# A hybrid decoder step: the projection stage in three passes over rounded high and low parts, its four heads written out

### Which function is being tuned?

```python
h = _rmsnorm(x, norm1_w) * (1.0 + sc1[:, None]) + sh1[:, None]
b_gate, c_gate, h_conv, q, k, v, g, z, u_a, u_b = _split_cols(h @ w_in)
pre = c_gate * h_conv                       # then a causal convolution of width 3
y_a = (b_gate * conv) @ w_out_conv
log_a = jax.nn.log_sigmoid(z @ w_gk + b_gk) / 16
o, S = _gla_chunked(q * DK_HEAD ** -0.5, k, v, log_a, gla_state)   # 4 heads, chunks of 64
y_b = (_rmsnorm(o, gla_norm_w) * jax.nn.silu(g)) @ w_out_gla
merged = jax.nn.sigmoid(u_a) * y_a + jax.nn.sigmoid(u_b) * y_b
x = x + g1 * (merged @ w_o)
...                                         # second norm, 64 experts, top 8, shared expert, last norm
```

### What was edited?

- Stage 1 writes the normalised activations over x itself (`xT`), after a wait for the store of x (`xT_out`), and then splits them: 8 ACT copies to `h_hi`, 8 DVE subtractions to `h_lo`. Both stay for stages 2 and 3.
- Stage 2 multiplies in three passes: 72 matrix instructions a block, 216 for v in place of 72. Every block of weights (49: z with 128 columns instead of 16, and 12 a head) is loaded alone into one of two buffers (`raw`), split by ACT and DVE, and kept in one of three places (`wx_hi`, `wx_lo`).
- The loop over the heads is written out. The norm of a head comes after q of the next. Attention steps come after every 14th matrix instruction, and DVE's convolution work and splits are handed out one after each step.
- `yc` and `og` hold one head only; `hT` is reused for q, k, the gates and the output.
- Stage 3 no longer splits `hT`, and reads the convolution result back without a wait. Rounding: products of the projection leave out low x low.

```diff
-        norm = Norm(g, "n1", 0, xT, g.hT, sq, rst)
+        norm = Norm(g, "n1", 0, xT, xT, sq, rst)
...
-            norm.dve(dve)
+            norm.dve(dve, (xT_out, 16))
...
+            act.wait_ge(norm.sample2, 1)
+            for k in range(KD):
+                act.wait_ge(norm.prompt, k + 1)
+                nc.scalar.activation(g.hx[0][:, k * T:(k + 1) * T], xT[:, k, :], ACT.Copy).then_inc(x_hi, 1)
...
+            for k in range(KD):
+                dve.wait_ge(x_hi, k + 1)
+                nc.vector.tensor_tensor(g.hx[1][:, k * T:(k + 1) * T], xT[:, k, :], g.hx[0][:, k * T:(k + 1) * T].bitcast(F32),
+                                        ALU.subtract).then_inc(x_lo, 1)
...
+NPROD = 72
+GLA_GAP = 14
...
+    order = [("z", 0)]
+    for h in range(HEADS):
+        order += [("gk", h), ("q", h)] + ([("norm", h - 1)] if h else [])
+        order += [(x, h) for x in ("k", "g0", "g1", "C0", "H0", "B0", "C1", "H1", "B1")]
+    order += [("norm", HEADS - 1)]
...
+            def weights(i):
+                if i >= 2:
+                    sp.wait_ge(w_lo, i - 1)
+                sp.dma_start(raw[i % 2][:], w_in[:, :, w_col(i):w_col(i) + P]).then_inc(raw_in[i % 2], 16)
...
+                k, rest = divmod(m, 3 * len(PIECES))
+                term, i = divmod(rest, len(PIECES))
+                wx, hx = ((0, 0), (0, 1), (1, 0))[term]
+                s, n = PIECES[i]
+                return nc.tensor.matmul(acc[:, i, 0:n], whl[wx][:, w, k, :], g.hx[hx][:, k * T + s:k * T + s + n],
+                                        start=(k == 0 and term == 0), stop=(k == KD - 1 and term == 2))
...
-            with pe.Fori(0, HEADS) as h:
...
+                product("q", h, wi(h, "q"))
+                if h:
+                    norm(h - 1)
+                for name in ("k", "g0", "g1"):
+                    product(name, h, wi(h, name))
...
+            for i in range(3):
+                split(i)
...
+            for h in range(HEADS):
+                if h:
+                    dve.wait_ge(s_out, 32 * h)
+                V.memset(S[:, 0, :], 0.0).then_inc(s_reset, 1)
...
-                sp.wait_ge(x_lo, 2 * q + 2)
                 sp.dma_start(g.hT[:, 2 * q:2 * q + 2, :], g.yc_d[2 * q:2 * q + 2].rearrange("k p t -> p k t")).then_inc(yc_in[q], 16)
...
             for k in range(KD):
-                split(hx, 0, k)
-            for k in range(KD):
-                split(bx, 1, k)
+                split(bx, 0, k)
             weights(1, 0)
```

More of the change, by code:

```diff
@@ L178, in build @@
             g.lastT = sm("lastT", [P, KD, 18])
[L179 to L183, removed]
+            with ExitStack() as split:
+                g.hx = [maker(split)(f"h_{x}", [P, KD * T + TS], F32R) for x in ("hi", "lo")]
                 stage1(g)
                 stage2(g)
-            stage3(g)
+                stage3(g)
             g.h2T = sm("h2T", [P, KD, T])
@@ L277, in stage1 @@
         xT = sb("xT", [P, KD, T])
+        slab = [sb(f"slab{i}", [P, KD, SW]) for i in range(2)]
         csig = sb("csig", [P, (NB + 1) * KD])
@@ L463, in head_order @@
     steps += [("score", NT), ("sample", 0), ("sample", 1), ("sample", 2), ("sample", 3)]
-    events, n = [], 0
+    due = {0: ["pads"], 1: ["h_mul", "tap0", "tap1", "tap2"], 2: ["b_mul"]}
+    events, n, later = [], 0, []
     for b in range(6):
-        for m in range(KD * len(PIECES)):
+        for m in range(NPROD):
             events.append(("mm", b, m))
-            if m % 4 == 3 and n < len(steps):
+            if (b * NPROD + m) % GLA_GAP == GLA_GAP - 1 and n < len(steps):
                 events.append(("gla", n, steps[n]))
                 n += 1
+                if later:
+                    events.append(later.pop(0))
         events.append(("block", b, None))
+        later += [(what, b // 3, b) for what in due[b % 3]] + [("split", b, None)]
     assert n == len(steps)
-    return events, len(steps)
+    return events + later, len(steps)
 def stage2(g):
@@ L565, in _ @@
             pool.wait_ge(zero_ready, 1)
[L566 to L578, removed]
@@ L580, in _ @@
             pool.wait_ge(y_zero, 16 * HEADS)
+            pool.wait_ge(yc_out, 16 * HEADS)
+            pool.wait_ge(s_out, 32 * HEADS)
+            pool.wait_ge(og_out, 16 * HEADS)
         @blk.sync
         def _(sp):
[L584 to L603, removed]
@@ L714, in _, with product, norm @@
+            def product(name, h, i):
+                acc = claim(name, h)
+                pe.wait_ge(w_lo, i + 1)
+                for m in range(NPROD):
+                    mm = piece(acc, (i + 2) % NSLOTS, m)
+                mm.then_inc(prod, 1)
+            def norm(h):
+                acc = claim("norm", h)
                 for e in range(2):
@@ new lines, in squares, with root @@
+            def squares(h):
+                act.wait_ge(o_copied, (h + 1) * NTT)
+                if h:
+                    act.wait_ge(og_done, h)
+                for e in range(2):
+                    A(sq[e], oT[:, e, :], ACT.Square).then_inc(osq_ready, 1)
+            def root(h):
+                product_done(act, "norm", h)
+                n = at["norm", h]
+                for d, s in zip(flat2(rt), slot2(g.acc[n % 2])):
+                    x = A(d, s, ACT.Sqrt, scale=1.0 / DV, bias=g.eps[:])
+                x.then_inc(free[n % 2], 1)
@@ new lines, in _ @@
+            for i in range(3):
+                split(i)
+            for h in range(HEADS):
+                if h:
+                    squares(h - 1)
+                product_done(act, "gk", h)
+                n = at["gk", h]
+                if h:
+                    slot_free(act, "B1", h - 1)
+                for d, s in zip(flat2(t2[:, 0:T]), slot2(g.acc[n % 2])):
+                    x = A(d, s, ACT.Identity, bias=g.vec[:, V_BGK + h:V_BGK + h + 1])
+                x.then_inc(free[n % 2], 1)
+                slot_free(act, "gk", h)
+                ch.step(A(t1[:, 0:T], t2[:, 0:T], ACT.Abs))
+                ch.step(A(t1[:, 0:T], t1[:, 0:T], ACT.Exp, scale=-1.0))
+                A(t1[:, 0:T], t1[:, 0:T], ACT.Ln, bias=1.0).then_inc(gate_lin, 1)
+                if h == 0:
+                    split(wi(h, "g0"))
@@ L918, in _ @@
-                assert ch.n == ch.per, (ch.n, ch.per)
+                        i.then_inc(free[n % 2], 1)
+            finish(HEADS - 1)
 def stage3(g):
```

567 lines of the change are left out of this document (325 added, 242 removed).

### What did one profiled run look like?

How to read it: one execution, slowest core, us unless ns; L and a number is a source line. 1 busy time by engine, 2 the same in 40 slices (tenths; PEclk the granted TensorE clock), 3 DMA queues, 4 the chain that set the end, 5 groups by cost and what they waited for, 6 DMA issues and landing times. The chain is left out here.

```text
span 3074.3 us, 39394 instructions
## 1 busy us (share of the span) xinstructions
PE 2641.6 (86%) x12012; PEld 2023.1 (66%) x12013; DVE 1311.5 (43%) x1657; ACT 913.9 (30%) x1021; POOL 324.1 (11%) x293
## 2 busy tenths in 40 slices
PE   8779999989999976999999684899999899999700
PEld 2247657657657646999998552687777777887600
DVE  1211131131131233122231852766777776657368
ACT  0210020020010003222121300665676666556300
POOL 0000000000000000000000036111111111111055
PEclk9989999989989987999999797899999999999855
DMA  7541051042133103123121302998999998869388
GB/s 267 179 165 42 21 188 41 21 153 68 31 103 106 21 30 115 41 57 84 43 76 50 118 3 87 334 327 286 318 347 355 354 324 314 301 230 325 114 315 286
DMA packets 331513, 510.05 MB, mean 166 GB/s; under 512 B 15324, under 2 KB 259398, under 8 KB 331448
## 3 DMA queue, kind: packets, MB, share of 16 engines
q1 hardware_dynamic: 279256, 323.34, 33.0%
q0 software_dynamic: 38080, 134.41, 11.8%
q10 hardware_dynamic: 14112, 51.39, 4.6%
HBM read 391.47 MB, written 117.62 MB: 166 GB/s over the span
## 5 line engine op out<-in xcount | busy, mean ns | idle before, releaser
L620 PE MATMUL acc<-hT,slab 128*128 128x384 f32 (+1 forms) x1920 | 633.8, 484 | 11.1 <-DMA slab<-w_in 11.1
L620 PEld LDWEIGHTS acc<-hT,slab 128*128 128x128 f32 x1920 | 365.3, 196 | 242.9 <-issue 46.3
L1799 DVE TENSOR_TENSOR wgul<-raw,wguh 128x1536 fp32r<-128x1536 f32 (+1 forms) x192 | 296.2, 1578 | 93.5 <-ACT wguh L1723 91.3
L1723 ACT ACTIVATE wguh<-raw 128x1536 fp32r<-128x1536 f32 (+1 forms) x192 | 244.1, 1336 | 94.7 <-issue 57.8
L1624 POOL DMA_INDIRECT xg<-h_d,idx x98 | 143.3, 1462 | 815.0 <-PE acc L1645 804.2
L1650 PE MATMUL side<-wguh,xe1l 128*128 x392 | 162.7, 415 | 12.7 <-issue 11.2
L1650 PE MATMUL side<-wguh,xe0l 128*128 x392 | 164.9, 421 | 7.4 <-DVE wgul L1799 7.4
L765 ACT ACTIVATE oT<-side 128x256 f32<-128x256 f32 (+1 forms) x36 | 13.4, 371 | 501.4 <-PE side L682 455.9
L1806 DVE TENSOR_TENSOR wdl<-rawd,wdh 128x2048 fp32r<-128x2048 f32 x64 | 146.5, 2290 | 28.1 <-ACT wdh L1729 26.8
L1651 PE MATMUL side<-wgul,xe0h 128*128 x392 | 155.9, 398 | 0.0
L1652 PE MATMUL side<-wguh,xe0h 128*128 x392 | 155.9, 398 | 0.0
(11 more groups left out here) (323 smaller groups left out, 4454.7 us busy)
## 6 DMA issues: line engine op xcount, KB each, us to landing
raw<-we_gate SPq DMA_DIRECT2D x64, 1024.0 KB, 6.7
raw<-we_up SPq DMA_DIRECT2D x64, 1024.0 KB, 10.8
rawd<-we_down SPq DMA_DIRECT2D x64, 1024.0 KB, 6.8
y_d<-ys ACTq DMA_DIRECT2D x98, 512.0 KB, 4.9
y_d<-zero POOLq DMA_DIRECT2D x4, 8192.0 KB, 27.1
slab<-w_ada SPq DMA_DIRECT2D x16, 1536.0 KB, 7.5
slab<-w_in SPq DMA_DIRECT2D x48, 512.0 KB, 10.9
wr<-w_in SPq DMA_DIRECT2D x16, 512.0 KB, 6.9
```

The source lines that it names most:

```text
L620: return nc.tensor.matmul(g.acc[slot][:, i, 0:n], w[:, k, col:col + P], g.hT[:, k, s:s + n], start=(k == 0), stop=(k == KD - 1))
L1723: A(wgu[0][:, p, lo:hi, :], raw[p][:, lo:hi, :], ACT.Copy).then_inc(gu_hi, 1)
L1799: V.tensor_tensor(wgu[1][:, p, lo:hi, :], raw[p][:, lo:hi, :], wgu[0][:, p, lo:hi, :].bitcast(F32), ALU.subtract).then_inc(gu_lo, 1)
```

### How fast was the old version?

| | |
|---|---|
| Three runs | 3079.89, 3070.54, 3072.86 us; median 3072.86 |
| Profiled execution: its span, the only time the profile gives of it | 3074.3 us |
| TensorE busy | 2641.6 us, 86% of the span |
| DVE / ACT / POOL busy | 43% / 30% / 11% |
| TensorE granted clock, mean | 0.927 of full speed |
| Stage 1 | 0 to 149 us |
| Stage 2 | 149 to 1158.7 us |
| Stage 3 | 1158.7 to about 1700 us |

### What was expected?

Stage 2 was taken to last as long as TensorE's matrix instructions plus the seams between heads. Terms of +18.2 - 62.4 - 40.7 - 20 - 15.2 - 9.5 = -129.6 gave a 2945 us span, 2944 beside the median; range 2908 to 2978.

### Did it help?

The kernel now needs 4.6% less time.

| | before | after |
|---|---|---|
| Median of the runs of the comparison | 3075.38 us | 2928.45 us (2923.64 to 2929.28, 4 runs) |
| Ratio | 1 | 0.9535, 95% interval 0.9516 to 0.9553 |
| Profiled span | 3074.3 | 2921.9 |
| TensorE's mean granted clock | 0.927 | 0.928 |

The forecast was 2944, its range 2908 to 2978. Against the span the sum said -129.6; the trace has -152.4. The profiled execution of after was the fastest of its four: its time was 2923.64 beside a median of 2928.45, so some 5 of the 23 us between the sum and the trace are this choice of execution.

What follows compares the result with a forecast made beforehand.

Steps and rivals of the forecast that it cites:

- up to the first q: Stage 1 and first products: waits for x's store and z's split weights start q at 206.7, 18.2 us more.
- six blocks and steps, 4 heads: Blocks between attention steps: 14.6 us falls to 12.0 each, steps unchanged; 62.4 us less over four heads.
- q, k, g0, g1: These blocks of each head: 244 us in all becomes 203, cold starts included; 40.7 us less.
- v: The v product of each head: 216 instructions of 256 columns, 31.4 us becomes 26.4; 20 us less in all.
- seams and the last norm: Between heads: 60 us becomes 44.4, with k waiting 7.5 us a seam for stored states; 15.2 us less.
- stage 3, to its third block: Start of stage 3: first block waits for weights alone, second starts without a cold start; 9.5 us less.
- rival B: In v, weight loads stand open instead of being hidden: 26 us more, 2970; chance 10%.
- Rival D: In the heads, written-out code starves TensorE of instructions: 260 us against 130 saved, 3204; chance 3%.
- E: In stage 2, passes don't keep stage 3's pace among float32 steps: only 6.5 us less; chance 1%.
- C: Inside heads, attention steps wait for DVE behind its long pieces: 29 us more, 2973; chance 8%.
- Rival A: At the seams, no wait, as states land sooner or the norm runs late: 31 us less, 2913; chance 16%.
- The steps are the same instructions and keep their cost.: Attention steps between blocks in stage 2: their cost was taken as unchanged, so no saving was counted.

Runs made afterwards that it cites:

- e2: Changed kernel with z copied ahead of DVE's third split, that of k's weights: 2915.70 us, ratio 0.9488 to the kernel before.
- e8: Changed kernel with the store of x issued behind the 12th slab of w_ada instead of the 16th: 2915.74 us, ratio 0.9491 to the kernel before.
- e5: Kernel before with its loop over heads written out on five engines, nothing else: 3040.59 us, ratio 0.9887 to the kernel before.
- e4: Changed kernel with stage 2's projection in float32, 24 instructions a block over the high parts alone: 3055.37 us, ratio 0.9944 to the kernel before.
- e1: Changed kernel with DVE's wait for stored states and clearing of S moved behind q's multiply and g1's split: 2898.24 us, ratio 0.9428.
- a0: The changed kernel run again unedited: 2928.72 us, ratio 0.9537 to the kernel before.
- e10: Changed kernel with the state wait moved, z copied before the third split and x stored behind the 12th slab: 2877.56 us, ratio 0.9369.

### Why the prediction came out 23 us short

Against the medians it was 16 short; the 23 are against the profiled execution. Term by term, from the span. A head's middle part runs from its first transpose to the end of B1; a seam from there to k, less q.

| | forecast | trace |
|---|---|---|
| up to the first q | +18.2 | +18.8 |
| six blocks and steps, 4 heads | -62.4 | -76.2 |
| q, k, g0, g1 | -40.7 | -42.8 |
| v | -20 | -21.6 |
| seams and the last norm | -15.2 | -18.7 |
| stage 3, to its third block | -9.5 | -12.8 |

The terms of the trace sum to -153.3; what follows gives back 0.9.

**Right.** The block (12.00); v, where 26.4 was taken between 26.4 and 33.0 and 25.9 came, so rival B falls; the causes of the cost at the start (the store, the splits of z, the copy of z behind the third split), of which e2 and e8 price the last and the first at 13 each; the wait at the seams, its cause and its place. Rival D falls: no issue wait inside a head, and e5 shows that written-out code is worth 30 us by itself. E falls with e4. C did not come as the kernel stands.

**Right by luck, in two places.** The first q came 0.5 us from its forecast because two errors cancelled. The first weights took 6.9 us, not 11.2, so that z started at 179.85 and not at 185.2. The weights of the third split, asked for 5.4 sooner in turn, took 19.7 us (179.82 to 199.5) and not 15.3. Rival A's price, 31, is near e1's 30.5, but it was 22.5 of waits and 8.4 of cold starts; the traces have 19.4 of waits and 5.5 between k and v, and the rest came from elsewhere.

**Wrong: "The steps are the same instructions and keep their cost."** 14 of the 23 are here (11 in a0). Take the middle parts of four heads, less 24 blocks at 14.6 (float32) or 12.0 (passes). The last column is the time in them at the lower clock, from the granted clock of each part:

| | four middle parts | steps alone | at the lower clock |
|---|---|---|---|
| before | 521.4 | 171.0 | 34.1 |
| e5, before, written out | 515.6 | 165.2 | 27.3 |
| e4, changed, in float32 | 509.6 | 159.2 | 27.3 |
| after | 445.2 | 157.2 | 27.3 |
| a0 | 448.3 | 160.3 | 34.1 |

Steps among three-pass blocks cost what they cost among float32 blocks (157 and 160 against 159), so the saving is no work of the passes. Two waits went. Those for `scm` in the earlier trace rows were 5.1 in before, 2.6 in e5 and none in e4 and after. Those of the transposes for `kendT` were 3.1 in before and e5 and are 0.5 in e4 and after. Together that is 7.7. The clock is the second cause: in before, heads 1 and 3 spent 20.5 us more at the lower level than heads 0 and 2 and were 9.8 longer, so a microsecond there cost some 0.48. By that price (an estimate) the clock gave 3.3 in after and nothing in a0, which is the whole difference between the two. Some 3 us stay open in both, 2 of them between e4 and after, where an error of 0.08 in the 14.6 of a float32 block would be enough. Writing the heads out took half of the `scm` waits and the 3.3 of the clock; the rest of both waits went with the other parts of the change, and which part did it wasn't tried. Windows of head 1 before, then of after (the column ahead of the last two is the granted clock):

```profile
570.00:580.00 10.00, 10.00 (x32) 6.24 (x32) 1.07 (x3) 0.38 (x1) 0.00 (x0) 0.84 0.00 0
610.00:620.00 10.00, 10.00 (x47) 8.13 (x45) 0.00 (x0) 0.00 (x0) 0.00 (x0) 0.70 0.00 0
620.00:630.00 10.00, 10.00 (x27) 5.61 (x27) 2.08 (x5) 0.28 (x1) 0.00 (x0) 0.78 0.00 0
```

```profile
570.00:580.00 10.00, 10.00 (x52) 8.77 (x51) 0.49 (x2) 1.34 (x2) 0.00 (x0) 0.72 0.00 0
580.00:590.00 10.00, 10.00 (x42) 8.52 (x41) 4.36 (x12) 0.00 (x0) 0.00 (x0) 0.76 0.00 0
```

TensorE is busy all through, and still drops to the lower level for some microseconds. What it did before it fell in head 1 of after, where the granted clock is 1.00 in 570 to 574.4 and 0.50 in 574.5 to 584.7:

```profile
571.91 1.95 PE L734 MATMUL side<-hT,s 128*128 128x8 f32 x16
573.80 0.43 PE L730 MATMUL side<-scm,v 64*128 64x64 f32 x2
574.16 3.31 PE L734 MATMUL side<-hT,s 128*128 128x8 f32 x16
577.40 2.07 PE L738 MATMUL side<-v,km 64*128 64x256 f32 x4
```

These are the state products of the sample tokens: 32 matrix instructions of 8 columns, which show as 3.9 us of busy time at the higher clock. Each head of before and of after has them, and each has a fall within 3 us of the start of the second batch. Heads 1 and 3 of before have a second dip (569.7 and 1051.0), right behind the wait of 1.3 for `scm`. Heads 0 and 2 have the same wait and no such dip; e5, with the wait at 0.6, has one dip in every head. The trace of before had the difference between its heads, 132.8 against 127.9, and I took the sum of the four heads as a fixed cost without asking where it came from. What decides how many dips a head has, and how long they last, wasn't tried.

**Sizes off by less.** The seams: I took 7.5 us of wait for each, from one landing time of the stores (17.3 and 19.4 after SP's and POOL's start); they were 9.1, 6.4 and 4.0. q to g1: 201.1 against 203. From k to v it was 37.8 to 38.4, so a cold start cost 1.8 to 2.4 there and not 2.8. Stage 3: the first block started 12.1 after the stage did, not 13.6, and the second came warm and without a wait, 14.4 after the first (1044.59 - 1030.21), where the forecast had some 16.

At the start two errors of opposite sign hid each other. The errors of all other terms had one sign and added up, and the range held because it took in A.

### What carries over to other kernels?

When an engine's work shrinks, list every wait that stood hidden behind the long work, with the time from which it would decide. Here a store, a wait and a copy moved in order (e1, e2, e8, together e10) gave 51 us on top of the change's 147. Before costing a part as unchanged, compare its repeats in the trace of before; where they differ by 5 us in 130, part of its cost is not its instructions. Move a large transfer to where the transfer engines are idle and the next load isn't wanted, not merely earlier: the same store gained nothing ahead of the slabs and 13 us four slabs later.

### What did the runs show of the hardware?

- A jump back at the end of this loop's body cost TensorE 8.4 to 13.3 us a time (end of B1 to v, before against e5): 4.6 to 8.5 us of issue wait and a cold start. Writing four heads out gave 30 us (e5), with no issue wait inside the straight code, at some 1160 matrix records a head too (after).
- Float32r matrix instructions of 256 columns, each with its own weight load of 128 columns, ran 0.120 us from start to start (after, v), close to the 0.107 of their columns alone.
- The time to land of one 512 KB block ranged from 7 us (the first of stage 2 in after, asked for at 170.53, taken by ACT at 177.48) to 20 (the third, 179.82 to 199.56), with POOL's zeros, issued at 174.42, in flight.
- A TensorE that is busy throughout can still fall to 1.2 GHz for some microseconds. In every head of before and after it did so at two batches of sixteen 8-column matrix instructions: granted clock 0.56 in 576 to 586 us of after, 10.00 of 10 us busy.
